# Rows of the next tile loaded by quarters, activation tables asked for ahead of the waits

**Profile.** One profiled execution on the slowest core, in us unless ns is written; L12 is line 12 of the kernel. 1 busy time (PEld: TensorE's weight loads), 2 busy tenths in 40 slices (PEclk: granted clock), 3 DMA queues, 4 the chain that ended last, 5 costly groups with the idle time before them and its releaser, 6 DMA issues.

```text
span 2742.6 us, 29634 instructions
## 1 busy us (share of the span) xinstructions
PE 1826.0 (67%) x10660; PEld 1233.9 (45%) x10660; DVE 1489.7 (54%) x4068; ACT 671.9 (24%) x1537; POOL 721.8 (26%) x650
## 2 busy tenths in 40 slices
PE   8998995548887956698766677676856433323333
PEld 7885784336565623376444566454644100000000
DVE  1854102445665648665544465666626677667764
ACT  1333201113354424332112256323301011010100
POOL 0000001113232312333222133223313544444441
PEclk9996997779998977799878788766978666656665
DMA  4330345758997876989978899989999999999997
GB/s 161 108 106 33 108 168 195 324 237 332 396 379 278 316 299 257 365 352 420 421 322 363 281 421 362 369 338 374 402 361 421 421 420 421 410 380 420 421 421 294
DMA packets 133890, 882.73 MB, mean 322 GB/s; under 512 B 15728, under 2 KB 22256, under 8 KB 31344
## 3 DMA queue, kind: packets, MB, share of 16 engines
q0 software_dynamic: 92880, 673.75, 60.5%
q1 hardware_dynamic: 24448, 171.37, 16.3%
q10 hardware_dynamic: 16416, 35.72, 4.0%
HBM read 860.80 MB, written 19.98 MB: 321 GB/s over the span
## 4 chain that ended last, share of the span: by engine, by line
PE 41%; DMA 34%; DVE 10%; ACT 6%; issue 5%; POOL 3%; ACTq 0%; SPq 0%; DVEq 0%; POOLq 0%
DMA uv<-in_exp_uv,idx 23%; PE psum L572 17%; PE psum L834 8%; PE psum L854 6%; DMA xs<-hx 4%; PE psum L586 3%; DVE uv L1478 3%; DMA srch<-scs 3%; POOL uv L546 2%; DMA scs<-work 2%; PE psum L695 1%; DMA w<-in_caches 1%; ACT work L1152 1%; ACT L1131 1%; DMA v<-in_exp_uv,idx 1%
## 5 line engine op out<-in xcount | busy, mean ns | idle before, releaser
L546 POOL DMA_INDIRECT uv<-in_exp_uv,idx x488 | 546.6, 1120 | 1673.2 <-PE psum L834 1050.8
L1478 DVE CUSTOM_DVE_ANT_0 uv<-uv,xs 128x1024 f32<-128x1024 f32 x488 | 590.5, 1221 | 389.7 <-DMA uv<-in_exp_uv,idx 286.1
L834 PE MATMUL psum<-uv,wst 128*32 128x512 f32 x1952 | 408.2, 838 | 406.3 <-DVE wst L1460 362.0
L572 PE MATMUL psum<-xn,w 128*128 128x256 f32 (+1 forms) x3072 | 608.9, 358 | 47.2 <-DVE kT L1212 19.1
L572 PEld LDWEIGHTS psum<-xn,w 128*128 128x128 f32 x3072 | 526.1, 200 | 153.6 <-issue 89.9
L834 PEld LDWEIGHTS psum<-uv,wst 128*32 128x32 f32 x1952 | 73.3, 135 | 612.3 <-DVE wst L1460 432.1
L1131 ACT ACTIVATE small<-small 128x4 f32<-128x4 f32 x160 | 32.8, 205 | 836.9 <-DVE small L1478 830.8
L872 ACT ACT_TABLE_LOAD x71 | 91.1, 1283 | 440.8 <-DVE srch L1418 224.9
L834 PE MATMUL psum<-v,wst 128*32 128x512 f32 x296 | 134.5, 827 | 44.2 <-DVE wst L1460 44.2
L1152 ACT ACTIVATE work<-consts,cols 128x128 f32<-128x128 f32 x464 | 138.0, 392 | 1.0 <-PE psum L854 1.0
L546 POOL DMA_INDIRECT v<-in_exp_uv,idx x74 | 85.5, 1156 | 192.5 <-PE psum L834 174.8
(11 more groups left out here) (174 smaller groups left out, 2386.8 us busy)
## 6 DMA issues: line engine op xcount, KB each, us to landing
w<-in_wts SPq DMA_DIRECT2D x144, 1024.0 KB, 9.3
xs<-hx ACTq DMA_DIRECT2D x20, 512.0 KB, 12.2
w<-in_caches SPq DMA_DIRECT2D x8, 1024.0 KB, 9.3
uv<-in_exp_uv,idx POOLq DMA_INDIRECT x488, 17.7
srch<-scs ACTq DMA_DIRECT2D x40, 128.0 KB, 7.5
scs<-work ACTq DMA_DIRECT2D x16, 256.0 KB, 9.0
u<-in_keys SPq DMA_DIRECT2D x3, 1024.0 KB, 9.2
hx<-y ACTq DMA_DIRECT2D x5, 512.0 KB, 10.0
```

The lines of the kernel that those rows point to most:

```text
L546: nc.gpsimd.indirect_dma_start(out=uv[SLOT[m]], out_offset=None, in_=exp_uv, in_offset=bass.IndirectOffsetOnAxis(ap=idx[k % IDX_RING][:, 4 ...
L572: last = nc.tensor.matmul(bank(n)[:, part * T:(part + 1) * T], wslot[position(n) % W_RING][:, k, part * P:(part + 1) * P], rows_of[:, k, : ...
L834: last = nc.tensor.matmul(psum[32 * j:32 * j + 32, s, :], wst[k % 2][:, j, :], uv[SLOT[item_of(4 * k + j)]][:, D + s * 512:D + (s + 1) * 512],
L1478: nc.vector.tensor_tensor_reduce(row, row, xs[:, j, :], 1.0, 0.0, ALU.mult, ALU.add, a_dot[k % 2][:, j:j + 1]).then_inc(dots, 1)
```

**Starting point.**

- median of 3 runs: 2742.02 us
- profiled execution, its own time: 2744.88 us
- its span, first to last instruction: 2742.6 us
- PE busy: 1826.0 us (67%)
- DVE busy: 1489.7 us (54%)
- ACT busy, POOL busy: 671.9 us, 721.8 us (26%)
- DMA: 882.73 MB, mean 322 GB/s

**Computes.**

```python
xn = rms_norm(x, g_mix)
q, k, v, c, gt = split(xn @ w_in)                       # 1024 -> 7168 columns
A = rms_norm(diff_attend(q, k, v), g_sub) @ w_attn_out  # 8 heads, two softmax maps each
C = silu(layer_norm(depthwise_conv31(glu(c)))) @ w_conv_out
h = x + (sigmoid(ga) * A + sigmoid(gc) * C) @ w_out
x2 = rms_norm(h, g_ffn)
# expert lookup, for each token t, each of 8 heads:
s = (x2 @ w_pq) scored against 2 x 128 keys; top 16 of each half, top 16 of the 256 sums -> idx, g
y[t] = h[t] + sum over 8 * 16 picks of g * gelu(expert_u[idx] . x2[t]) * expert_v[idx]
```

**Modification.** Four things. HOLD goes from 5 to 3. `own_table` asks for its set itself, and every request for a set, `exp_and_log` too, stands ahead of the waits of its user. The row load is cut in quarters: `reload` loads quarter j by four DMAs of 128 KB as soon as the old tile's last dot on that quarter (q = 124 + j) is done, if the next tile's rows are stored by then in the written order; the first three are issued in ACT's stream at gather q = 125, 126 and 127, the fourth at q = 0 of the next tile, where also all four of tile 0 are. And DVE waits for quarter j alone, with a semaphore for each, ahead of the first dot on it.

```diff
--- before.py
+++ after.py
@@ -172,7 +172,7 @@
 
 
 GATHERS_PER_US = 0.42
-HOLD = 5
+HOLD = 3
 COST_GLU = (7, 7, 5)
 COST_CONV = (10, 10, 7)
 COST_ATTEND = (5, 5, 4)
@@ -439,7 +439,8 @@
     spread_ps = psum[:, 7, 0:32].rearrange("p (j k c) -> p j k c", j=4, k=2)
 
     keys_in, gffn_in, head_ready = sem("keys_in"), sem("gffn_in"), sem("head_ready")
-    consts_in, hist_in, xT_in, x_in, xs_in = [sem(n) for n in ("consts_in", "hist_in", "xT_in", "x_in", "xs_in")]
+    consts_in, hist_in, xT_in, x_in = [sem(n) for n in ("consts_in", "hist_in", "xT_in", "x_in")]
+    xs_in = [sem(f"xs_in{j}") for j in range(4)]
     sc_stored, sc_landed = [[sem(f"{n}{s}") for s in range(2)] for n in ("sc_stored", "sc_landed")]
     w_landed = [sem(f"w_landed{s}") for s in range(W_RING)]
     uv_landed = [sem(f"uv_landed{s}") for s in range(SLOTS)]
@@ -872,7 +873,9 @@
                 nc.scalar.preload_act_table_set(table[0])
 
         def own_table(name):
-            table[0] = name
+            if table[0] != name:
+                table[0] = name
+                nc.scalar.preload_act_table_set(name)
 
         def square(s, src, n):
             if s >= 2:
@@ -890,10 +893,10 @@
         def root(g, i, n, scale):
 
             a, r = AUX * g + i, RZ * g + i
+            exp_and_log()
             act.wait_ge(aux_ps, a + 1)
             if r >= 2:
                 act.wait_ge(rz_used, r - 1)
-            exp_and_log()
             nc.scalar.activation(rz[r % 2][:, 0:n], aux(a)[:, 0:n], ACT.Ln, scale=scale, bias=eps).then_inc(aux_read, 1)
             act.wait_ge(aux_read, a + 1)
             nc.scalar.activation(rz[r % 2][:, 0:n], rz[r % 2][:, 0:n], ACT.Exp, scale=-0.5).then_inc(root_ready, 1)
@@ -909,10 +912,10 @@
         def glu_out(g, j):
             n = block_number(g, GLU + j)
             T = T_OF[g]
+            own_table("sigmoid_and_others")
             act.wait_ge(blk_ps, n + 1)
             if j >= 2:
                 act.wait_ge(blk_dve, emptied(n - 2))
-            own_table("sigmoid")
             nc.scalar.activation(sq[j % 2][:, 0:T], bank(n)[:, T:2 * T], ACT.Sigmoid).then_inc(gate_ready, 1)
 
         @front.part
@@ -1047,18 +1050,18 @@
                 square(SQUARES * g + 24 + j, y[g][:, j, :], T)
             root(g, 18, T, 1.0 / D)
             for j in range(DT):
+                own_table("silu_and_others")
                 act.wait_ge(y_norm, DT * g + j + 1)
-                own_table("silu")
                 nc.scalar.activation(y[g][:, j, :], y[g][:, j, :], ACT.Silu, bias=col(C_BCLN + j), scale=col(C_GCLN + j)).then_inc(y_ready, 1)
 
         @front.part
         def gates_out(g, j):
             n = block_number(g, MERGE + 2 * j)
             T = T_OF[g]
+            own_table("sigmoid_and_others")
             act.wait_ge(blk_ps, n + 1)
             if j >= 2:
                 act.wait_ge(blk_dve, emptied(n - 3))
-            own_table("sigmoid")
             nc.scalar.activation(sq[j % 2][:, 0:T], bank(n)[:, 0:T], ACT.Sigmoid, bias=col(C_BGATE + j))
             nc.scalar.activation(sq[j % 2][:, T:2 * T], bank(n)[:, T:2 * T], ACT.Sigmoid, bias=col(C_BGATE + DT + j)).then_inc(blk_act, 1)
 
@@ -1084,6 +1087,7 @@
                 for c in range(2):
                     last = nc.scalar.activation(xn[g][:, 4 * c:4 * c + 4, t * P:(t + 1) * P], psum[:, 5 + c, :].rearrange("p (c t) -> p c t", c=4), ACT.Copy)
                 last.then_inc(x2T_done, 1)
+                stored[0] += 1
 
         @front.part
         def query_out(g, h):
@@ -1116,25 +1120,36 @@
                     act.wait_ge(best_ready, n - 1)
                 act.dma_start(sc[n % 2].rearrange("p m k -> p (m k)"), scs[h, :, tile, :]).then_inc(sc_landed[n % 2], 16)
             elif piece == 3:
+                exp_and_log()
                 act.wait_ge(best_ready, n + 1)
-                exp_and_log()
                 nc.scalar.activation(ex, bs, ACT.Exp, bias=nb, accum_out=esum).then_inc(exp_ready, 1)
+
+        stored, loaded = [0], [0]
+
+        def reload(pieces):
+
+            while loaded[0] < pieces:
+                tile, j = divmod(loaded[0], 4)
+                act.wait_ge(hx_stored[tile], 32)
+                if tile >= 1:
+                    act.wait_ge(dots, PER_TILE * (tile - 1) + H_AT + j + 1)
+                for a in range(4):
+                    act.dma_start(xs[32 * a:32 * a + 32, j, :], hx[tile * P + 32 * j:tile * P + 32 * j + 32, D:2 * D]).then_inc(xs_in[j], 16)
+                loaded[0] += 1
 
         def gather(i):
             tile, q = divmod(i, PER_TILE)
             if i % 4 == 0 and i > 0:
                 k = i // 4 - 1
+                own_table("gelu_apprx_tanh_and_others")
                 act.wait_ge(dots, 4 * k + 4)
                 if k >= 2:
                     act.wait_ge(diag_ready, k - 1)
-                own_table("gelu")
                 nc.scalar.activation(a_act[k % 2], a_dot[k % 2], ACT.Gelu_apprx_tanh).then_inc(acted, 1)
+            if q > H_AT and tile + 1 < stored[0]:
+                reload(4 * (tile + 1) + q - H_AT)
             if q == 0 and tile < TILES:
-                act.wait_ge(hx_stored[tile], 32)
-                if tile >= 1:
-                    act.wait_ge(dots, PER_TILE * tile)
-                for a in range(4):
-                    act.dma_start(xs[32 * a:32 * a + 32, :, :], hx[tile * P:(tile + 1) * P, D:2 * D].rearrange("(j t) n -> t j n", j=4)).then_inc(xs_in, 16)
+                reload(4 * (tile + 1))
             if (q == 7 and tile >= 1) or i == GATHERS + 1:
                 act.wait_ge(y_done, tile)
                 act.dma_start(y_s if tile == TILES else y_p[(tile - 1) * P:tile * P, :], uv[SLOT[h_item(tile - 1)]][:, 0:D]).then_inc(y_stored, 16)
@@ -1467,9 +1482,9 @@
                 nc.vector.tensor_tensor(both, both, acc, ALU.add).then_inc(y_done, 1)
             if i >= GATHERS:
                 return
-            if q == 0:
-                dve.wait_ge(xs_in, 64 * (tile + 1))
             k, j = divmod(i, 4)
+            if q < 4:
+                dve.wait_ge(xs_in[j], 64 * (tile + 1))
             if k >= 2 and j == 0:
                 dve.wait_ge(acted, k - 1)
             m = item_of(i)
```

**Estimate beforehand.** The last 780 us were taken as bound by DMA bytes, with DMA running dry in places earlier; 9 + 17 + 0 + 8 - 3 + 2 = 33 us gave a median of 2709 us, range 2685 to 2735 (own range 2694 to 2724).

**Effect.** Change in run time: -1.7%.

In fast runs on one chip the kernel before took 2739.71 us (median of 4, 2735.09 to 2743.04) and the changed kernel 2696.46 us (median of 4, 2690.32 to 2697.2). The ratio is 0.9828, with an interval of 0.9807 to 0.9849: 47 us or 1.7% faster by the ratio. The prediction was 2709 us, 33 us faster, in a range of 2685 to 2735. The profiled execution took 2696.99 us.

The account below looks back on a forecast made before the run.

Parts of the forecast that it names:

- The stalls, 9 + 17 - 3: DVE's row-load waits ahead of tiles 1 and 2 go, winning 9 and 17 us; ACT's added DMA issues cost 3.
- The bound of 0 for tiles 3 and 4: Row-load stalls ahead of tiles 3 and 4, where DMA engines stay full: removing them wins 0; far bound 57.8 us.
- The load's own rate: While rows load, DMA moves 286 GB/s at full share; quarters keep the piece shape and stay as slow: 0 us.
- Tables: 71 loads at L872 moved ahead of waits: 8 us, bounds 0 and 19.7; requesting gelu and gate sets changes nothing.
- HOLD: Shorter hold gets two more gathers done by the front's group 1, outside the full stage: +2 us, bounds -3 and +5.
- What would show it: Profile signs: idle before first dots under 3 us (tiles 1, 2), under 10 (3, 4); last stage within 10 us.
- A (absorbed): Rival: DMA mostly full from 1045 to 1960, so half of 9 + 17 remains; gain 9, 2733 us; chance 0.2.
- B (the tail gains): Rival: the load stops halving the rate, or the front is released more than counted; gain 58, 2684 us; chance 0.15.
- C (ACT in lockstep): Rival: ACT waits for three single dots and falls behind at tiles 1 and 2; slower, 2753 us; chance 0.1.

Follow-up runs that it names:

- `e_early12`: Changed kernel with the early quarter issue taken from tiles 3 and 4, their four quarters issued together at q = 0: 2694.69 us, ratio 0.9814.
- `e_tables`: Kernel before with all table requests moved ahead of the waits, HOLD at 5 and row load whole: 2726.22 us, ratio 0.9939.

**Why the prediction was right.**

The time came from where the steps said, but two terms were too small, so 33 us became 43 (by medians) to 50. The measured 2696.46 us is near the lower end of the forecast's own range of 2694 to 2724. The parts measured alone add up to 23 + 17 + 11 = 51 us, beside 47 and 50 for the whole, but this is partly luck. The pairs do not add up: quarters and HOLD together gave 24 us and not 34, tables and quarters 36 and not 40.

**The stalls, 9 + 17 - 3: right in the sum.** 23 forecast, 23 measured with HOLD at 5. In the changed kernel the first dots of tiles 1 and 2 have no idle time at all. The bound of 0 for tiles 3 and 4 is borne out by `e_early12`. The split between the boundaries was less good. With the quarters alone the lead over the kernel before (how much earlier the same dot starts) grows from 1.7 to 6.9 us at tile 1's boundary, and from 7.0 us at dot 255 to 23.0 at dot 320, so some 5 and 16 rather than 9 and 17, less the issues. And the 16 came while 13.65 us of waits were still there. With HOLD at 3 the same quarters gave 13 us, so the agreement of 23 with 23 holds for one of two ways to measure it. Whether ACT's sixteen issues eat the rest of the first was not tried; just ahead of tile 1's first dot DVE waits 4.27 us for ACT's gelu in the changed kernel, 3.52 before.

**The load's own rate: right.** The pieces load at 274 to 292 GB/s at full share beside 286, and the order of the copies changes nothing. The Trainium skill's rule on 32 partitions and 8 of 16 ports (SBUF — State Buffer, "Door 1: The DMA port swizzle") agrees with this low rate; as no run had another shape of copy, the ports themselves are not shown.

**Tables: mis-sized.** 8 forecast, 17 measured, near the upper bound of 19.7. I took the middle because "the next releaser is often close behind". For the search it was: 223 us of idle time, and about 3 us came of it. For the norms it was not: a norm's log waits for PE (158.0 us of the 170.5 at L900) and the front's next matmuls wait for its result, so that a load in it can count whole. That the norms carry most of the gain is shown, this reason for it is argued. On the chain that ended last the loads for exp and log fell from 19 pieces of 19.7 us in all to 7 pieces of 9.0 us in `e_tables`. That is 10.7 of the 17 us; where the rest came from is not shown. Asking for the other sets by hand did nothing, as the step said. But they are on the path: on the chain of the changed kernel the loads for gelu, sigmoid and silu have 27 pieces, 31.9 us in all, more than those for exp and log ever had. Asking earlier can't hide them, as only 21.6 us of idle time stand before all 119; what fewer switches of the set would bring was not tried.

The size of 17 is also what the Trainium skill's drain of 1380 ns (ScalarE: Activation LUTs, "What ACT_TABLE_LOAD costs") would have made of this term. The match looks like chance, for no drain shows: 1.30 us from load to user, and 11.6 us of idle time before 86 gelu loads, 0.13 each.

**HOLD: mis-sized, and outside its bounds.** +2 in -3 to +5 forecast; measured 11 alone, 1 on top of the quarters, 9 to 13 on top of tables and quarters. The count of two gathers was right: LIVE's front begins at gather 256 of the written order instead of 254. The failed step is the price, which took the bytes of these two gathers, "moved out of the tail at best", for the whole effect. The hold shifts every later gather against the front's pieces. In group 1's search stage the old order left the DMA engines idle, and the new one fills most of it (0.84 to 0.93). At tile 2 it also decides whether the quarters come in time, as above. Which pieces collided in the search stage, why HOLD gives 1 us on top of the quarters and 9 to 13 with the tables too, and what costs the 28 us with HOLD at 1 stays open.

**What would show it.** DVE's idle time before the four dots is 0, 0, 4.20 and 2.56 us, the last two for gathers; no 10 us without DMA behind tile 2's first dot; 71 loads as before, now ahead of the idle time. The lead at dot 448 is 50.3 us and at dot 639 47.9 us, so the full stage became 2.4 us longer, within the 10 allowed. One detail was wrong: I had every quarter landed before its first dot, and at tile 4 the third and fourth are waited for, 4.30 and 3.70 us, in the full stage. There such waits have no cost that can be seen (`e_early12`).

**The rivals.** A (absorbed) falls: the stage around 1045 to 1960 was at a share of 0.90, not full, and took the gain. B (the tail gains) had two branches. The first, a faster load in the tail, falls: the tail gave nothing. The second, "the front is released more than I count", is in kind what happened, through tables and HOLD, though B gave it no price of its own. The measured time is 12.5 us from the forecast's 2709 and 12.5 us from B's 2684, so the time alone does not choose between them; the tail does. C (ACT in lockstep) falls: tables and quarters together gave 36 us, and at tile 1 ACT's first exp behind gather 127 had stood 7.97 us waiting for DVE's maximum, so ACT was not late.

**What to carry to other kernels.**

A stall is worth what it empties downstream: 88 us of wait were removed here, and those in the stage that is bound by bytes were worth nothing that can be told, as a run with 47 us of them put back shows. A load that an in-order consumer waits for can be cut in the order of use, and issued earlier piece by piece; at tile 1 the cut alone took the wait from 8.93 to 1.0 us, at tile 2 only the early issue did, for 11 to 13 us. An engine's setup instruction goes ahead of the wait, but its gain need not be where the idle time is greatest: the norms gave 14 us, the search and attention with more idle time about 3. A constant that shifts the interleaving of two streams is to be measured at several values: from 5 to 3 gave 9 to 13 us, from 3 to 1 lost 28. And parts that are measured alone can add up to the whole although their pairs do not, so measure the pairs too.

**What the runs showed of the hardware.**

Sixteen DMA issues in a row hold ACT for 7.6 us (457.25 to 464.85), and a table load behind them waits as long. The timeline of ACT at tile 0, in the changed kernel, shows the last fifteen:

```profile
457.61 7.24 ACTq L1137 DMA_DIRECT2D xs<-hx  x15
464.88 1.28 ACT L878 ACT_TABLE_LOAD   x1 [7.24 <-issue]
```

While the row load runs, the DMA engines move less at the same share: at 1.01 to 1.03 they move 274 to 292 GB/s during tile 4's load, and 418 over the stretch before it at 1.02. And a table set asked for by hand behind a wait is loaded behind it, while the compiler's own load stood ahead of the wait: 86 + 16 loads with 13.1 us of idle time before them in all against 71 with 440.8. The user of a load starts 1.30 us after it, so a load of 1.283 us delays it by no more than its own length.
